# The causal mask of an attention's diagonal blocks: a select on GpSimd in place of matrix passes

**Profiler page.** One profiled execution on the slowest core, in us unless ns is written; L12 is line 12 of the kernel. 1 busy time (PEld: TensorE's weight loads), 2 busy tenths in 40 slices (PEclk: granted clock), 3 DMA queues, 4 the chain that ended last, 5 costly groups with the idle time before them and its releaser, 6 DMA issues.

```text
span 1182.2 us, 22688 instructions; the slowest of 8 cores (1176.2 to 1182.2 us)
## 1 busy us (share of the span) xinstructions
PE 1126.8 (95%) x8356; PEld 590.5 (50%) x8356; DVE 488.8 (41%) x774; ACT 559.5 (47%) x738; POOL 243.3 (21%) x243
## 2 busy tenths in 40 slices
PE   6499989999999999999999999999999999999994
PEld 2265566666666665544444444444444444444441
DVE  2458653333333331152222564344433334444366
ACT  3769768878878888942222332111111111111352
POOL 0015440000000000042222003332333333232320
PEclk8889989999999999999999999999999999999997
DMA  8955012010010040074000923040403132130024
GB/s 187 250 160 147 2 28 45 2 34 2 2 34 2 2 82 2 2 139 103 1 1 1 206 88 72 1 72 1 72 1 72 16 56 38 34 66 7 1 107 179
DMA packets 19803, 68.39 MB, mean 58 GB/s; under 512 B 3168, under 2 KB 3328, under 8 KB 15232
## 3 DMA queue, kind: packets, MB, share of 16 engines
q0 software_dynamic: 6880, 31.54, 15.7%
q1 hardware_dynamic: 12528, 35.36, 9.6%
q10 hardware_dynamic: 288, 0.03, 0.0%
HBM read 89.34 MB, written 8.98 MB: 83 GB/s over the span
## 4 chain that ended last, share of the span: by engine, by line
PE 89%; DMA 6%; DVE 2%; issue 1%; ACT 1%; SPq 0%; DVEq 0%; POOL 0%; ACTq 0%; POOLq 0%
PE pss L632 19%; PE pss L649 18%; PE pss L467 10%; PE pss L345 7%; PE pss L487 6%; PE pss L342 5%; PE pss L616 4%; PE pss L580 4%; PE pss L585 4%; PE pss L545 2%; PE pss L540 2%; PE pss L511 2%; PE pss L361 2%; PE pss L369 2%; PE pss L601 1%
## 5 line engine op out<-in xcount | busy, mean ns | idle before, releaser
L1026 DVE TENSOR_TENSOR x1T<-pss,x1T 128x512 f32<-128x512 f32 x256 | 176.2, 691 | 249.2 <-PE pss L649 221.3
L754 ACT ACTIVATE PT<-pss 128x1024 bf16<-128x1024 f32 x224 | 225.3, 1025 | 35.7 <-PE pss L487 21.9
L797 ACT ACTIVATE rl<-pss 128x512 f32<-128x512 f32 x128 | 76.4, 598 | 334.3 <-PE pss L632 331.5
L632 PE MATMUL pss<-h2T,fup 128*128 128x512 bf16 x1024 | 226.2, 379 | 1.7 <-DVE x1T L1014 1.7
L649 PE MATMUL pss<-aT,fdn 128*128 128x512 bf16 x1024 | 226.9, 379 | 0.8 <-DVE x1T L1026 0.8
L1136 POOL TENSOR_TENSOR aT<-rl 128x512 bf16<-128x512 f32 x128 | 133.9, 1047 | 261.1 <-ACT rl L797 261.1
L632 PEld LDWEIGHTS pss<-h2T,fup 128*128 128x128 bf16 x1024 | 100.1, 98 | 122.7 <-issue 2.2
L649 PEld LDWEIGHTS pss<-aT,fdn 128*128 128x128 bf16 x1024 | 100.2, 98 | 122.2 <-issue 2.2
L487 PEld LDWEIGHTS pss<-V,PT 128*128 128x128 bf16 x2176 | 104.2, 98 | 54.9 <-issue 2.6
L487 PE MATMUL pss<-V,PT 128*128 128x65 bf16 x2176 | 118.7, 194 | 2.0 <-DVE yaT L967 2.0
L467 PE MATMUL pss<-QA,KA 86*128 86x512 bf16 (+3 forms) x320 | 85.9, 350 | 4.9 <-DMA QB<-astgq 2.7
(11 more groups left out here) (149 smaller groups left out, 1202.3 us busy)
## 6 DMA issues: line engine op xcount, KB each, us to landing
xbuf<-xown SPq DMA_DIRECT2D x8, 1024.0 KB, 8.6
xbuf<-xprev SPq DMA_DIRECT2D x8, 1024.0 KB, 10.2
xres<-xown SPq DMA_DIRECT2D x32, 256.0 KB, 4.7
fup<-w_up POOLq DMA_DIRECT2D x8, 1024.0 KB, 10.3
fdn<-w_down POOLq DMA_DIRECT2D x8, 1024.0 KB, 14.8
out<-ostg SPq DMA_DIRECT2D x32, 256.0 KB, 2.1
Wb<-wmrg POOLq DMA_DIRECT2D x8, 768.0 KB, 14.0
Wp<-wpair POOLq DMA_DIRECT2D x12, 256.0 KB, 9.0
```

The costliest lines, as they stand in the source:

```text
L632: ins = e.matmul(ps(fc), fup[e8 % 2][:, kc * 512 + fc * 128:kc * 512 + (fc + 1) * 128], h2T[:, kc * T + I * 512:kc * T + (I + 1) * 512], s ...
L754: e.activation(out=PT[k % 3][:, :], in_=ps(sb, 2), func=AF.Exp, scale=0.125).then_inc(a_e, 1)
L797: e.activation(out=rl[n % 2][:, fc * 512:(fc + 1) * 512], in_=ps(fc), func=AF.Relu, scale=1.0).then_inc(a_rl, 1)
L1026: e.tensor_tensor(xsl(dc, I), ps(4 + dc % 4), xsl(dc, I), ALU.add).then_inc(v_dn, 1)
```

**Starting point.**

| | before |
|---|---|
| time, median of 3 | 1182.41 us |
| profiled execution | 1183.78 us |
| its span, slowest core | 1182.2 us |
| TensorE busy | 1126.8 us (95%) |
| ScalarE busy | 559.5 us (47%) |
| VectorE busy | 488.8 us (41%) |
| GpSimd busy | 243.3 us (21%) |
| mask passes (L470) | 128, median 219 ns, from 167.9 to 502.2 us |

**Computes.**

```python
def forgetting_attention(q, k, v, logf):
    c = jnp.cumsum(logf, axis=1)
    for i in range(s // Q_BLOCK):                      # Q_BLOCK = 128
        logits = jnp.einsum('bqhd,bkhd->bhqk', q[:, s0:e], k[:, :e]) * scale
        logits = logits + c_bh[:, :, s0:e, None] - c_bh[:, :, None, :e]
        mask = qpos[:, None] >= jnp.arange(e)[None, :]
        p = jax.nn.softmax(jnp.where(mask, logits, -jnp.inf), axis=-1)
        outs.append(jnp.einsum('bhqk,bkhd->bqhd', p, v[:, :e]))

def reference(x, ...):                                 # batch 4, 4096 frames, width 1024
    h = rmsnorm(x, norm1_g)
    q, k, v, f_logit, u, sv, gates = split(h @ w_in)   # 8 heads of 64
    y_a = forgetting_attention(q, k, v, log_sigmoid(f_logit + b_f)) @ w_a
    y_b = spatial_gating(gelu(u), gelu(sv), ...) @ w_b
    x = x + (sigmoid(g_a) * y_a + sigmoid(g_b) * y_b) @ w_o
    h2 = rmsnorm(x, norm2_g)
    x = x + square(relu(h2 @ w_up)) @ w_down
    return rmsnorm(x, normf_g)
```

**Modification.** The bf16 mask tile and the 128 matrix passes that add it (identity times mask) to the scores are gone. Instead GpSimd runs an `affine_select` in place on the 128x128 corner of the stored exponentials, which writes zero where the key is after the query, after the group's exponential and before its weighted sum. In GpSimd's program the clearing of the second buffers moves behind group 9, the load of the third pair's weights in front of the loop, and three later loads of weights stand between selects.

```diff
             def scores(k):
...
                 for i, j in enumerate(blks):
-                    dg = diag and i == 1
                     ins = e.matmul(pss[:, (sb + i) * 512 + c0:(sb + i + 1) * 512], kt[0:rows, j * 128:(j + 1) * 128],
-                                   qt[0:rows, I * 512 + c0:(I + 1) * 512], start=True, stop=not dg)
-                    if dg:
-                        ins = e.matmul(pss[:, (sb + i) * 512 + c0:(sb + i) * 512 + c0 + 128], identb[:], trimaskb[:], start=False, stop=True)
+                                   qt[0:rows, I * 512 + c0:(I + 1) * 512], start=True, stop=True)
                 ins.then_inc(p_s, 1)
...
             def weighted(k):
...
                 w.wait_ge(a_e, k + 1)
+                if diag:
+                    w.wait_ge(g_tri, diag_no[k] + 1)
...
         @block.gpsimd
...
-            load(trimaskb[:], cst_d[:, 384:512], d_trimaskb)
...
-            w.wait_ge(v_h, 64)
-            w.wait_ge(p_norm, 8)
-            w.wait_ge(d_gone, 48)
-            w.wait_ge(d_aug[0], 64)
-            w.wait_ge(p_mix, 16)
-            clear_rows(1)
-            e.memset(V4[1][:, :, :, 64], 1.0).then_inc(g_one, 1)
             w.wait_ge(p_unit, NU)
             for j in range(3):
                 load(Wp[0][j][:], wpair_d[2, j], d_Wp[0][j])
-            w.wait_ge(p_fill, 20)
...
+            for k in range(G):
+                c0 = groups[k][4]
+                if k in diag_no:
+                    own_block = PT[k % 3][:, 512 + c0:640 + c0]
+                    w.wait_ge(a_e, k + 1)
+                    e.affine_select(own_block, own_block, [[1, 128]], ALU.is_ge, 0.0, base=0, channel_multiplier=-1).then_inc(g_tri, 1)
+                if k == 9:
+
+                    w.wait_ge(v_h, 64)
+                    w.wait_ge(p_norm, 8)
+                    w.wait_ge(d_gone, 48)
+                    w.wait_ge(d_aug[0], 64)
+                    w.wait_ge(p_mix, 16)
+                    clear_rows(1)
+                    e.memset(V4[1][:, :, :, 64], 1.0).then_inc(g_one, 1)
+                elif k == per_pair:
+                    w.wait_ge(p_fill, 20)
+                    for j in range(3):
+                        load(Wp[1][j][:], wpair_d[3, j], d_Wp[1][j])
+                elif k == 2 * per_pair:
+                    w.wait_ge(p_fill, 40)
+                    load(Wb[0][:], wmrg_d[0], d_Wb[0])
+                elif k == 3 * per_pair:
+                    w.wait_ge(p_fill, 60)
+                    for dc in range(1, 4):
+                        load(Wb[dc][:], wmrg_d[dc], d_Wb[dc])
```

More of the change, by code:

```diff
@@ L35 @@
 C_Q, C_K, C_V, C_F, C_U, C_SV, C_GA, C_GB = 0, 512, 1024, 1536, 1544, 2056, 2568, 3592
-CST = 128 * 4
+CST = 128 * 3
 XSLOT = [0, 1, 2, 3, 4, 0, 1, 2, 3, 4, 0, 1, 2, 3, 0, 1]
@@ L158, in build @@
             turn_at[k + 4] = 4 * groups[k][0] + groups[k][1]
+    diag_no = {}
+    for k in range(G):
+        if groups[k][5]:
+            diag_no[k] = len(diag_no)
     ylast = {}
@@ L183, in build @@
         identb = palloc("identb", 128, BF16)
-        trimaskb = palloc("trimaskb", 128, BF16)
         onesb = palloc("onesb", 128, BF16)
@@ L294, in build @@
         sem = lambda n: st.enter_context(nc.semaphore(n))
-        d_gains, d_wf, d_bfb, d_trif, d_identb, d_trimaskb, d_wsTb, d_lng, d_lnbT, d_bsT, d_bexp = [
-            sem("d_" + n) for n in ("gains", "wf", "bfb", "trif", "identb", "trimaskb", "wsTb", "lng", "lnbT", "bsT", "bexp")]
+        d_gains, d_wf, d_bfb, d_trif, d_identb, d_wsTb, d_lng, d_lnbT, d_bsT, d_bexp = [
+            sem("d_" + n) for n in ("gains", "wf", "bfb", "trif", "identb", "wsTb", "lng", "lnbT", "bsT", "bexp")]
         d_Wp = [[sem("d_Wp%d%d" % (i, j)) for j in range(3)] for i in range(2)]
@@ L319, in build @@
             sem("v_" + n) for n in ("eps", "const", "one", "h", "z", "ws", "w", "tot", "x", "cs", "hl", "ms", "aq", "stg", "bs", "st", "mv", "tv", "nm", "sm", "uv", "fill", "rc", "y", "ya", "m1", "x1", "h2", "dn", "o")]
-        g_zero, g_one, g_ms, g_ak, g_vln, g_mg, g_a = [sem("g_" + n) for n in ("zero", "one", "ms", "ak", "vln", "mg", "a")]
+        g_zero, g_one, g_ms, g_ak, g_tri, g_vln, g_mg, g_a = [sem("g_" + n) for n in ("zero", "one", "ms", "ak", "tri", "vln", "mg", "a")]
         block = st.enter_context(nc.Block())
@@ L520, in turn @@
                 ins.then_inc(p_turn, 1)
-            w.wait_ge(d_trimaskb, 16)
             scores(0)
@@ L1221, in _consts @@
     ones = np.ones((128, 128), np.float32)
-    trimask = np.where(np.arange(128)[:, None] <= np.arange(128)[None, :], 0.0, NEG).astype(np.float32)
-    return [ident, tri, ones, trimask]
+    return [ident, tri, ones]
 def _blocks(r):
```

**Effect.** About level: a run takes 0.26% more time than it did.

| | before | changed |
|---|---|---|
| time, median | 1182.93 us | 1186.52 us |
| ratio to before | | 1.0026 (95%: 1.0015 to 1.0036) |
| profiled execution, span of the slowest core | 1182.2 us | 1185.0 us |
| attention, mean of eight cores | 332.8 us | 335.7 us |
| of that, shortest and longest core | 332.3 to 333.5 us | 334.9 to 336.6 us |

The change makes the kernel slower by 0.26%, some 3 us. The changed kernel's median is that of 11 executions, some of them disturbed; the ratio leaves those out. It grew by 3.0 us on the mean of the cores, and that is the difference to explain: what follows the start of the last exponential took 679.5 us before and 679.2 after.

The account below looks back on a forecast made before the run. The prediction took TensorE to bound the stretch where the change acts. It set 6 us gained against 2.5 (clearing), 1 (weight issues) and 2 us (selects' waits) lost: near no change, 1181.5 us, range 1177 to 1192.

Parts of the forecast that it names:

- The gain, 0.054 us a pass and 6 us in all: TensorE's diagonal groups: each of 128 removed mask passes saves about 0.054 us, 6.9 us together, counted as 6 us.
- The select takes 0.45 us, 0.7 us with both handshakes: GpSimd, between exponential and weighted sum: 0.45 us for 128 columns, estimated from memsets, 0.7 us with both handshakes.
- The clearing costs 2.5 us once, from group 12 on: GpSimd's clearing of second buffers ends near 187; group 12's result is wanted by 184.6: about 2.5 us lost once.
- The triple weight issues cost 0.5 us twice: GpSimd's triple weight issues of 1.6 us between selects: perhaps 0.5 us lost twice, 1 us in the sum.
- The selects' waits cost 2 to 3 us, 0.1 us in each of 32 heads: First diagonal groups: the select barely fits, some 0.1 us lost in each of 32, 2 to 3 us in all.
- The 0.65 us of slack: First diagonal group: exponential ends at 290.35, TensorE wants the result near 291.0, leaving 0.65 us for the select.
- Sum: Whole kernel: 6 us gained against 2.5, 1 and 2 us lost, near no change.
- The strongest way to slower: A GpSimd select of about 1 us: 0.5 us lost in 32 heads, some 15 us, about 1194 us.

**Why the prediction was wrong.**

**The main cause.** The kernel became slower because GpSimd's queue is in order and TensorE now waits for short selects (0.29 us) in it, while longer work stands between them: the clearing of the second buffers (8.1 us from its first memset to its last), and the issues of weight loads (1.6 us for three). Moved to places where full groups follow, with all selects kept, the same work cost next to nothing: the ratio to the kernel before went from 1.0026 to 0.9979 and attention from 335.7 to 330.0 us. Stretch by stretch, against a run with the clearing alone moved, the clearing cost 2.2 us and the issues 2.8 us. Beside it the selects' own waits cost 3.1 us, against 5.8 us that the passes' removal gained.

**The forecast** was 1181.5 us with a sum of 6 us gained and 5.5 lost, and a range from 1177 to 1192; the kernel came out 0.26% slower, not near no change, though within the range. The mechanisms were named rightly, and two terms were too small, by 3 us together. That the time lay within the range says little, for the range spans 15 us.

- *The gain, 0.054 us a pass and 6 us in all.* Right: the kernel before with its mask left out is 5.8 us shorter in attention. The Trainium skill, "TensorE: Matmul & The Clock Gate", section "Wait — 56ns, not 53.3ns?", gives 55.6 ns from start to start for 128 columns at the full clock; the trace agrees, with 0.055 to 0.057 us in most heads.
- *The select takes 0.45 us, 0.7 us with both handshakes.* It takes 0.29 us, and 0.54 us from the end of the exponential to the weight load (0.13 us before the select, 0.12 behind it). The estimate from a memset of 128x64 in 0.42 us was too high.
- *The clearing costs 2.5 us once, from group 12 on.* Right in kind and place, 2.2 us. The Trainium skill, the same page, section "Architectural detail: the array is 16× 32×32, not 1× 128×128", calls GpSimd strictly first in, first out, for each of its own small cores; the trace agrees: three selects whose exponentials had ended start only behind the last memset, 2.3 us after the first was ready.
- *The triple weight issues cost 0.5 us twice.* **This step failed.** They cost 1.1 and 1.5 us, and with the single issue's 0.2 us 2.8 us. They stand after groups 80 and 240, the first of a pair, where eight diagonal groups follow one another and none is full. No row had been read at those groups, and the 0.5 us was a guess that left most of the 1.6 us to slack; TensorE in fact stood 1.01 and 1.08 us for the select behind the issue. After the second of these waits three of the eight cores got half the clock for 3.4 us, for which the sum had no term: in the first eight groups of the last pair they lost 2.7 us against the kernel before, the other five 1.6.
- *The selects' waits cost 2 to 3 us, 0.1 us in each of 32 heads, and entered the sum with 2.* The total was 3.1 us, half as much again as the sum had, and the place was wrong. The 0.65 us of slack had been read in one head of an early pair, behind full groups with a projection quarter in each, and there it holds, for 0.54 us fit into it: with selects and passes both in the kernel such heads are as long as before. In the last pair, where some groups have no projection work, TensorE starts scores on the very exponential that the select waits for; there a first diagonal group lost 0.2 us, and the pair 1.9. The first heads of the second and third pair, where no full group gives slack, lost 0.3 us each. One head was taken for all.
- *Sum.* It entered 2 us for the selects and 1 us for the issues where the runs have 3.1 and 2.8. With what the runs showed for every term the same sum gives 2.3 us slower, of the 3.0 that attention grew.
- *The strongest way to slower, a select of about 1 us and 1194 us,* did not come, for the select took 0.29 us. The way that came true was longer work in front of short.

**What to carry to other kernels.**

When the critical engine is made to wait for an engine that was off the path, everything else in that engine's queue is on the path too: list what stands between the short instructions, and put it where the longest stretch without one follows. Here that was the difference between 0.26% slower and 0.21% faster. Read the slack behind a new dependency at its tightest place, the stage with the least work between producer and consumer (here the last pair and each pair's first head), not in a typical one; and measure "the old cost left out, nothing in its place" early, for it bounds what any replacement can win (here 5.8 us, of which even well placed selects kept 2.7).

**What the runs showed of the hardware.**

A short wait was followed by half the clock on some cores. On cores 3, 4 and 6 TensorE stood 1.08 us at the start of the last pair, after 252.6 us at the full clock, and was granted 0.50 for 3.4 us (on core 3 from 430.9 us). The wait was not all: with smaller ones just before it TensorE was busy for 1.41 of the last 3.00 us on core 3. On core 1 it was busy for 1.39 of the 3.00 us up to the end of the same wait, and kept the full clock. Core 3 first, then two stretches of core 1, the columns being length, busy time and count of PE, PEld, DVE, ACT and POOL, granted clock, DMA share and GB/s:

```profile
427.90:430.90 3.00, 1.41 (x17) 0.71 (x15) 1.78 (x4) 1.97 (x4) 2.35 (x6) 0.99 0.00 0
...
424.90:427.90 3.00, 1.39 (x17) 0.74 (x16) 1.76 (x4) 1.94 (x4) 2.37 (x6) 1.00 0.00 0
...
428.00:431.20 3.20, 2.89 (x35) 1.57 (x34) 1.20 (x3) 1.96 (x3) 0.62 (x3) 1.00 1.00 159
```

All eight cores had that wait of about 1.1 us, three fell. In the run with only the clearing moved all eight had it again, and two fell. Of the first wait, the one behind the clearing (1.8 to 1.95 us), the same can be told: core 0's ended at 178.9 us and it was granted half the clock from 179.9 us, while the other seven kept the full clock after theirs. What decides it can't be told from these runs. The three cores had back at the end what the fall cost them in attention (1.2 us): their part behind the last exponential was 1.6 to 2.2 us shorter than before, and the half-clock stretch that the other five show near 1150 us is missing in them. Whether one follows from the other was not tested, and it is doubtful: with the mask left out cores 1, 2, 6 and 7 lack the stretch near 1150 us too, with no fall at the last pair.

A select over 128 columns of bf16 in SBUF takes 0.29 us on GpSimd (median of 128, the longest 0.41 us). It starts 0.13 us after the end of the exponential that it waits for, when GpSimd is free (293.82 to 293.95), and TensorE's weight load follows its end by 0.12 us (490.30 to 490.42), which is the soonest seen here. A memset of 64 columns with gaps took 0.41 us.
